# Moving norm sums, pairing two down tiles and sharing the last products in an encoder layer

## The diff under test

There are four parts. In the last down group, the first two tiles both run 13 of their 14 activation tiles first, and then the 14th of each. The norm sums at the start of the gate stage stand after the matmuls of gate tile 1 instead of tile 0, and the norm sum of the block before stands ahead of the gate matmuls of step 3 instead of behind them. In the last block GpSimd adds up to tile 45's square instead of tile 46's, and TensorE adds the squares of tiles 46 and 47 in its sum. Of the 16 last products, those of steps 34, 38, 42 and 45 are GpSimd's instead of VectorE's.

```diff
+        POOL_LAST = (34, 38, 42, 45)
...
-                        for i in range(n):
+                        held = p == 2 and j < 2
+                        for i in range(n - held):
                             if j == 0:
                                 pe.wait_ge(*d_f.at(("act", p0 + i)))
                             for bk in range(2):
                                 m = mm(ps[:, bs[bk], :], wt(w, n, 128)[:, i, :], actb[(p0 + i) % 31][:, bk * 512:(bk + 1) * 512], i == 0, i == n - 1)
-                        m.then_inc(*pe_d.mark(dn))
-                        used(w, pe_d, dn)
+                        if held and j == 1:
+                            pe.wait_ge(*d_f.at(("act", p0 + n - 1)))
+                            for d in (dn - 1, dn):
+                                for bk in range(2):
+                                    m = mm(ps[:, DB[d % 4][bk], :], wt(WDN[p] + d - dn + 1, n, 128)[:, n - 1, :],
+                                           actb[(p0 + n - 1) % 31][:, bk * 512:(bk + 1) * 512], False, True)
+                                m.then_inc(*pe_d.mark(d))
+                                used(WDN[p] + d - dn + 1, pe_d, d)
+                        elif not held:
+                            m.then_inc(*pe_d.mark(dn))
+                            used(w, pe_d, dn)
...
+                    if j == 3 and bk > 0:
+                        pe.wait_ge(*d_p.at(("b", g - 4)))
+                        pe.wait_ge(*p_g.at(("sum", bk - 1, 15)))
+                        norm_sum(bk - 1, 1, 7)
                     for kc in range(16):
...
-                    if g == 0:
+                    if g == 1:
                         pe.wait_ge(*d_f.at("sums"))
                         norm_sum(0, 0, 6)
                         norm_sum(1, 0, 7)
...
                     if j == 3 and bk > 0:
-                        pe.wait_ge(*p_g.at(("sum", bk - 1, 15)))
-                        norm_sum(bk - 1, 1, 7)
                         pe.wait_ge(*d_p.at(("rstd", bk - 1, 1)))
...
-            pe.wait_ge(*p_g.at(("sum", 2, 14)))
+            pe.wait_ge(*p_g.at(("sum", 2, 13)))
             mm(ps[:, 0, 0:n], onesf, hac3[:, c0:c0 + n], True, False)
+            pe.wait_ge(*a_p.at(("sq", 46)))
+            mm(ps[:, 0, 0:n], onesf, sqc[0][:, 0:n], False, False)
             pe.wait_ge(*a_p.at(("sq", 47)))
...
-            while fin:
-                store_ready(fin.pop(0))
+            for g in fin:
+                if g not in POOL_LAST:
+                    store_ready(g)
...
-            for g in range(47):
+            for g in range(46):
...
+            c0, n = GB[2]
+            for g in POOL_LAST:
+                hd = h[:, g % 16, c0:c0 + n]
+                pl.wait_ge(*a_p.at(("rstd", 2, 1)))
+                pl.wait_ge(*a_p.at(("scaled", g)))
+                pl.wait_ge(*d_p.at(("h", g)))
+                pl.tensor_tensor(out=hd, in0=hd, in1=rffn[:, c0:c0 + n], op=ALU.mult).then_inc(*p_g.mark(("y", g)))
```

More of the change, by code:

```diff
@@ L1133, in scalar_program @@
                 j = g % 16
-                ac.wait_ge(*d_p.at(("y", g)))
+                ac.wait_ge(*(p_g if g in POOL_LAST else d_p).at(("y", g)))
                 ac.dma_start(out=y_d[j, :, c0:c0 + n], in_=h[:, j, c0:c0 + n]).then_inc(*y_tail[j % 4 // 2].mark(g, 16))
@@ L1821, in sync_program @@
                 c0, n = GB[bk]
-                sp.wait_ge(*d_p.at(("y", g)))
+                sp.wait_ge(*(p_g if g in POOL_LAST else d_p).at(("y", g)))
                 sp.dma_start(out=y_d[j, :, c0:c0 + n], in_=h[:, j, c0:c0 + n]).then_inc(*y_out[j % 4].mark(g, 16))
```

## The computation

```python
def rms_norm(x, g):
    return x * rsqrt(mean(x * x, axis=-1) + EPS) * g

h = h + conv_glu_ffn(rms_norm(h, g_ffn), w_up, conv_w, conv_b, w_down)  # ends in (silu(g) * u) @ w_down
gate = sigmoid(rms_norm(h, g_ple) @ w_ple_gate)
h = h + (p @ w_ple_up) * gate
return rms_norm(h, g_final)
```

## The kernel as it stood

| what | value |
|---|---|
| median of 3 runs | 1928.51 us (1925.26 to 1951.72) |
| time of the profiled execution | 1923.94 us |
| span of its slowest core, core 7 | 1922.4 us |
| spans of the 8 cores | 1917.0 to 1922.4 us |
| granted TensorE clock, every core | 0.995 or 0.996 |
| TensorE matmul busy | 1872.8 us (97%) |
| VectorE / ScalarE / GpSimd busy | 978.1 / 770.8 / 226.3 us |
| TensorE's share of the chain that ended last | 92% |

### Profiler output for the unedited kernel

How to read it: one execution, slowest core, us unless ns; L and a number is a source line. 1 busy time by engine, 2 the same in 40 slices (tenths; PEclk the granted TensorE clock), 3 DMA queues, 4 the chain that set the end, 5 groups by cost and what they waited for, 6 DMA issues and landing times.

```text
span 1922.4 us, 34045 instructions; the slowest of 8 cores (1917.0 to 1922.4 us)
## 1 busy us (share of the span) xinstructions
PE 1872.8 (97%) x11906; PEld 1092.4 (57%) x11906; DVE 978.1 (51%) x1339; ACT 770.8 (40%) x1454; POOL 226.3 (12%) x326
## 2 busy tenths in 40 slices
PE   5999999999999999999999999999999999999996
PEld 2444455655556666666666545666644666644555
DVE  2654232226765555546666413666621566634568
ACT  4623201018999999853222100222200222233665
POOL 5520000000000000010000000000000000001232
PEclk9999999999999999999999999999999999999998
DMA  9872163643015455674444444444444464445613
GB/s 237 204 166 44 17 116 52 107 73 74 31 28 111 88 94 96 112 135 72 74 76 75 76 79 77 77 77 78 73 72 80 77 107 76 69 77 85 111 46 131
DMA packets 62914, 170.67 MB, mean 89 GB/s; under 512 B 9120, under 2 KB 23840, under 8 KB 62624
## 3 DMA queue, kind: packets, MB, share of 16 engines
q0 software_dynamic: 35136, 125.65, 39.3%
q1 hardware_dynamic: 26320, 41.54, 7.8%
q10 hardware_dynamic: 1296, 1.31, 0.2%
HBM read 279.42 MB, written 8.39 MB: 150 GB/s over the span
## 4 chain that ended last, share of the span: by engine, by line
PE 92%; DMA 3%; DVE 2%; issue 1%; ACT 1%; SPq 0%; POOL 0%; DVEq 0%; ACTq 0%; POOLq 0%
PE ps L394 92%; DMA big<-xo 2%; DVE big L1140 1%; ACT big L846 1%; DMA big<-xa 1%; SPq L1734 0%; POOL big L1675 0%; DVE big L1149 0%; DVE big L1143 0%; ACT L846 0%; SPq L1724 0%; DVE big L1204 0%; DVEq L1829 0%; SPq L1717 0%; DVEq L1610 0%
## 5 line engine op out<-in xcount | busy, mean ns | idle before, releaser
L394 PE MATMUL ps<-big 128*128 128x342 bf16 (+4 forms) x11906 | 1872.8, 325 | 39.1 <-DMA big<-wk 11.3
L394 PEld LDWEIGHTS ps<-big 128*128 128x128 bf16 (+1 forms) x11906 | 1092.4, 98 | 818.8 <-issue 94.3
L846 ACT ACTIVATE big<-big 128x1024 f32<-128x1024 f32 (+11 forms) x550 | 414.1, 779 | 867.9 <-DVE big L1140 682.3
L1140 DVE TENSOR_TENSOR big<-big 128x342 f32<-128x342 f32 (+10 forms) x402 | 283.4, 715 | 171.2 <-ACT big L846 146.7
L1143 DVE SCALAR_TENSOR_TENSOR big<-big 128x1024 f32<-128x1024 f32 (+3 forms) x252 | 272.0, 1080 | 150.7 <-ACT big L846 138.2
L1140 DVE TENSOR_TENSOR big<-ps,big 128x1026 f32<-128x1026 f32 (+6 forms) x247 | 201.9, 836 | 255.8 <-PE ps L394 248.2
L846 ACT ACTIVATE big<-ps 128x342 bf16<-128x342 f32 (+1 forms) x816 | 311.0, 517 | 7.2 <-PE ps L394 2.2
L1140 DVE TENSOR_TENSOR big<-big,ps 128x342 f32<-128x342 f32 (+1 forms) x96 | 82.8, 865 | 273.4 <-PE ps L394 273.4
L846 ACT ACTIVATE big<-ps,big 128x512 bf16<-128x512 f32 (+1 forms) x74 | 47.3, 642 | 215.6 <-PE ps L394 215.6
L1666 POOL DMA_DIRECT2D big<-wup x88 | 46.5, 528 | 543.5 <-PE ps L394 509.3
L1666 POOL DMA_DIRECT2D big<-wo x48 | 25.4, 530 | 410.2 <-PE ps L394 394.7
(11 more groups left out here) (26 smaller groups left out, 74.4 us busy)
## 6 DMA issues: line engine op xcount, KB each, us to landing
big<-wup POOLq DMA_DIRECT2D x88, 512.0 KB, 5.6
big<-wo POOLq DMA_DIRECT2D x48, 512.0 KB, 6.6
big<-wdn POOLq DMA_DIRECT2D x32, 480.0 KB, 5.5
big<-xa SPq DMA_DIRECT2D x24, 512.0 KB, 6.4
big<-xo SPq DMA_DIRECT2D x16, 512.0 KB, 20.2
big<-wg POOLq DMA_DIRECT2D x16, 512.0 KB, 14.1
big<-wdn POOLq DMA_DIRECT2D x16, 448.0 KB, 5.0
y<-big SPq DMA_DIRECT2D x32, 192.0 KB, 1.9
```

Of the source, the lines that this page charges most:

```text
L394: return pe.matmul(out, lhsT=lhsT, rhs=rhs, start=start, stop=stop)
L846: return ac.activation(out=out, in_=in_, func=func, **kw)
L1140: return ve.tensor_tensor(out=out, in0=a, in1=b, op=op)
```

## A guess before measuring

From the last down group on, TensorE was taken to bound the kernel, its few waits and the short tail moving the end. Terms 1.5 + 2.0 + 1.5 + 1.35 = 6.3 us; forecast 1921.5 us, range 1917.5 to 1926 us.

## On the chip

Run time stayed within half a per cent, down by 0.34%.

The changed kernel takes a median of 1922.38 us over 16 runs, the kernel before 1928.36 us over 16 runs beside them. The ratio is 0.9966, with a 95% interval of 0.9957 to 0.9975, so the change is worth about 6.5 us (4.8 to 8.3 us). Some executions of either kernel are longer, with a lower granted TensorE clock on cores of one die or of both; the ratios here leave them out, the medians do not.

A forecast was written before the change was run, and what follows sets the result against it.

The forecast's parts named there:

- The start of the last down group: Down group's start: a second tile's 26 matmuls, about 6 us, precede the activation-tile wait, so all 1.5 us go.
- The start of the gate stage: Gate stage's start: gate tile 1's matmuls fill TensorE's 2.02 us wait for the sum of squares; about 2.0 us go.
- The two middle norms: Mid-stage norms: waits for VectorE's scale line, 1.6 us together, go, less perhaps 0.2 us in block three; 1.5 us summed.
- The squares on TensorE: Tail: the last two squares on TensorE bring nothing; the last sum waits for tile 47's square, behind ScalarE's table load.
- The last products: Tail: VectorE's 16 products take 5.45 us, 12 about 4.1 us; four on GpSimd end sooner; 1.35 us gained.
- the other case: Tail: GpSimd's products double VectorE's beside them, 12 in 8.2 us, 2.7 us more; part of a slower case, about 1931 us.

## Review

### Why the prediction was right in the sum and wrong in one of its terms

The main cause of the measured gain, 6.5 us by the ratio, is that TensorE no longer idles where the last down group and the gate stage start and in the middle of the gate stage. Single stages in the traces, from the last up matmul on, give 5.21 us less on every core and a further 1.68 us less on those cores whose clock had dropped, and a longer tail, from the last gate-stage matmul to the end, takes 1.40 us back. The prediction was 6.3 us in sum and a time of 1921.5 us; measured were 1922.38 us. That the sum came out is luck: one gain was left out and one loss was taken for a gain. The forecast time does not follow from the sum either: 6.3 us less than the 1928.5 us before is 1922.2 us, and no term is given for the other 0.7 us.

- **The start of the last down group: right.** It forecast that 1.5 us of waiting go when a second tile's matmuls run in front of the wait; the stage lost 1.66 us on all cores.
- **The start of the gate stage: the wait right, the clock left out.** It forecast 2.0 us for the wait on the sum of squares. With this norm alone put back behind gate tile 0, the first two gate blocks took 2.19 us longer on every core, and 1.69 us longer again on three of eight. On these TensorE's granted clock fell to 0.5, its 1.2 GHz level, for 3.41 us behind the wait, as on four of eight cores of the kernel before. With the wait filled by 12 matmuls in the old order, no core showed it and all took 99.48 us, where the kernel before took 99.48 us on four cores and 101.16 us on four. So idle time, and not the float32 sums behind it, let the clock fall, and on 7 of the 16 cores traced with this wait it cost 3.9 us and not 2 us.
- **The two middle norms: right, a little less.** It forecast 1.6 us of waits less perhaps 0.2 us, wrote 1.5 us into the sum, and 0.98 us in the second block and 0.38 us in the third came, 1.36 us together; the 0.98 us is what is left of the gain in the first two blocks with the first norm put back. It named GpSimd's sum as what may come just in time in the third block; the trace shows 0.2 us left in a wait for VectorE's scale line, for VectorE is then still at products and additions ahead of it.
- **The squares on TensorE: right that they bring nothing.** After the change TensorE still waits 1.75 us for ScalarE's last square. The last products even begin 0.2 us later, counted from the last gate-stage matmul, but not through these squares: ScalarE's table load, which its last square has to wait for, begins 2.85 us behind that matmul instead of 2.68 us.
- **The last products: wrong, and of the wrong sign.** It forecast 1.35 us less by taking four of VectorE's 16 products at 0.34 us each and assuming that GpSimd's four run free beside the 12; the tail got 1.40 us longer, and with the four products put back it was 1.22 us shorter again. This is the step that failed. The prediction did name the other case, in which GpSimd's products double VectorE's, and priced it as 12 slow products in 8.2 us; only the four beside GpSimd's were slow, and the 12 took 5.93 us.

Two things were wrong in that step. The first shows in windows of the tail after the change, with the five engines' busy time in the order TensorE's matmuls and weight loads, VectorE, ScalarE, GpSimd (then granted clock and the share and GB/s of the DMA engines):

```profile
1910.72:1913.89 3.17, 0.00 (x0) 0.00 (x0) 3.17 (x4) 0.00 (x0) 2.97 (x4) 0.50 0.38 127
1913.90:1916.65 2.75, 0.00 (x0) 0.00 (x0) 2.75 (x9) 0.00 (x0) 0.00 (x0) 0.50 0.78 262
```

Beside GpSimd's products VectorE does four in 3.17 us, 0.79 us each; when GpSimd has ended, eight take 2.75 us (the ninth counted is the end of the fourth). So the two engines, with four each, finish eight products in the time in which VectorE alone does nine. With the four put back on VectorE, the tail fell from 17.67 to 16.45 us. With the second factor read from PSUM by VectorE, 12 products took 4.07 us beside GpSimd's four in 2.69 us: what cannot run side by side is the reading of two SBUF operands on both.

In the tail both engines also read the same factor, but that is not needed. The trace of the kernel before holds the case already, in the gate stage, where GpSimd adds squares while VectorE adds to `h` and the two share no operand:

```profile
1838.43 0.56 DVE L1140 TENSOR_TENSOR big<-big 128x384 f32<-128x384 f32 x1
...
1842.36 1.00 POOL L1712 TENSOR_TENSOR big<-big 128x384 f32<-128x384 f32 x1 [5.53 <-ACT big L846]
1842.51 1.27 DVE L1140 TENSOR_TENSOR big<-big 128x384 f32<-128x384 f32 x1
```

The same kind of addition takes 0.56 us alone and 1.27 us beside GpSimd's, on all 8 cores. The prediction could have read there that the four products would not run free.

The Trainium skill's page "SBUF — State Buffer", section "Who interferes with whom", says so: a VectorE instruction with two SBUF inputs contends with a GpSimd instruction that reads SBUF, and one with at most one SBUF input, outside the two-port modes, does not. The traces agree, with 0.79 us a product against 0.34 us. Its page "GPSIMD Engine Reference", section "4.1 Engine selection", advises VectorE for elementwise work and puts GpSimd at about half its speed for two inputs; here GpSimd's four undisturbed products take 0.67 us each against 0.34 us each on VectorE.

The second thing is that there was hardly anything to gain. Even with undisturbed products the tail stayed at 16.45 us, as with 16 products on VectorE, because the 16 last stores land about 0.38 us apart, slower than VectorE alone makes products. With eight of the stores left out and the same products, the tail was 14.46 us. A term for work that feeds a queue needs the pace of the queue beside it; the forecast had only that of the engine.

What stays open: about 1 us of the timed gain beyond the traced stages, within its interval; why ScalarE and VectorE end their gate-stage work nearly 0.2 us further behind TensorE; and whether the 16 stores are paced by their number, their bytes or their two queues, since the eight left out were all of one queue. The pair of down tiles was not put back by itself: its 1.66 us rest on the stage in which nothing else changed. And the times do not show the loss in the tail, only the traces do: with the four products put back the ratio was 0.9979 on another occasion, a smaller gain than the change's 0.9966, though that kernel's traced stages are 1.2 us shorter.

### What to carry to other kernels

An idle wait of TensorE can cost more than its length, because the clock may fall behind it; independent matmuls put into the wait save both, and the granted clock in narrow windows shows whether there is a second part to save. Before work is shared out between VectorE and GpSimd, look at whether both read two SBUF operands: here they then held each other up, and VectorE alone was faster (16 products in 5.45 us, against 5.93 us for 12 with four on GpSimd); an operand in PSUM on VectorE's side let them run together. In a tail that ends in stores, compare the pace of the stores with that of the engine that feeds them before making the engine faster.

### What the runs showed of the hardware that was not expected

- One idle time of 2.02 us, with a single matmul and 0.28 us of idle time ahead of it, let the granted clock fall to 0.5 for 3.41 us on 7 of 16 cores; the single waits of 1.50 us and 0.81 us elsewhere in the kernel before show no such stretch.
- VectorE's product of 128x256 float32 keeps the same pace, one every 0.34 us, whether its second operand is in SBUF or in PSUM, when nothing disturbs it.
- The issue of a store on ScalarE's queue takes 0.34 us in the median with 16 products on VectorE, and up to 0.70 us with 12 there and four undisturbed on GpSimd, where the stores fall behind the products; with half of the stores left out it is 0.37 to 0.42 us.
